# Where a kernel's zero fills are issued: all 32 in one attention block instead of 15, 15 and 2

### What is the reference?

```python
def first_block(...):
    mod = cond @ w_ada[l] + b_ada[l]
    h = rms_norm(x, g_pre_mix[l]) * (1.0 + sc1) + sh1
    proj = h @ w_in[l]
    y_mla = mla_attention(...)      # 8 heads, full causal attention
    y_dsa = dsa_attention(...)      # 8 heads, the 128 keys that an index score selects
    mix = jnp.concatenate([y_mla, y_dsa], axis=-1) @ w_o[l]
    x = x + gt1 * rms_norm(mix, g_post_mix[l])
    h2 = rms_norm(x, g_pre_ffn[l]) * (1.0 + sc2) + sh2
    ffn = moe_ffn(h2, ...)          # 32 experts, 4 per token
    x = x + gt2 * rms_norm(ffn, g_post_ffn[l])
```

### Which lines change?

`mla_stages` no longer passes `aside` to its attention block, `dsa_stages` passes it as it is, and `zero_later_blocks` loops over all 32 experts by itself. The call in the routing block is gone; the waits behind it stay.

```diff
-def mla_stages(core, proj, y, hT, cos, sin, W, prepare, aside):
+def mla_stages(core, proj, y, hT, cos, sin, W, prepare):
...
-        attention_stage(core, units, QK1 ** -0.5, prepare, aside=lambda pool: aside(pool, range(15)))
+        attention_stage(core, units, QK1 ** -0.5, prepare)
...
-        attention_stage(core, units, HD ** -0.5, alibi, aside=lambda pool: aside(pool, range(15, 30)))
+        attention_stage(core, units, HD ** -0.5, alibi, aside=aside)
...
-    def zero_later_blocks(self, pool, experts):
+    def zero_later_blocks(self, pool):
...
-        for e in experts:
+        for e in range(E):
...
         @block.gpsimd
         def _(pool):
-            moe.zero_later_blocks(pool, range(30, E))
             pool.wait_ge(*moe.zeroed(16 * E))
```

More of the change, by code:

```diff
@@ L1072, in first_mixer @@
             index_stages(core, proj, sel)
-            mla_stages(core, proj, y, hT, cos, sin, W, selection(core, sel, best), aside)
+            mla_stages(core, proj, y, hT, cos, sin, W, selection(core, sel, best))
             dsa_stages(core, proj, y, hT, posf, W, sel, aside)
```

### What did one profiled run look like?

The page is one execution under the profiler, slowest core; times in us unless marked ns, Lnnn a source line. Parts: engine busy times, 40 slices in busy tenths (PEclk is TensorE's granted clock), DMA queues, the critical chain, the costliest instruction groups (busy, mean ns, idle before and its releaser), DMA issues. The chain is left out here.

```text
span 3277.0 us, 41278 instructions
## 1 busy us (share of the span) xinstructions
PE 2931.9 (89%) x13577; PEld 2322.9 (71%) x13577; DVE 2191.4 (67%) x3087; ACT 1620.0 (49%) x2103; POOL 113.4 (3%) x130
## 2 busy tenths in 40 slices
PE   6766798359999999999999688899999998899998
PEld 5554566348888888888888476568888775578887
DVE  6536853559999999999999655554444464554444
ACT  5322232158888888888888333433233324332232
POOL 0001010100000000000000200000000000000000
PEclk9877558579999999999999799999999999999999
DMA  9303480369999999999999621123233321133232
GB/s 351 135 19 124 168 289 0 148 217 374 383 386 390 382 384 391 385 382 390 389 379 383 224 85 51 33 84 108 80 102 103 122 65 32 46 116 97 82 99 90
DMA packets 275542, 660.94 MB, mean 202 GB/s; under 512 B 21870, under 2 KB 114302, under 8 KB 275419
## 3 DMA queue, kind: packets, MB, share of 16 engines
q1 hardware_dynamic: 245986, 549.20, 45.2%
q0 software_dynamic: 22592, 87.45, 7.4%
q10 hardware_dynamic: 6840, 22.65, 1.7%
HBM read 583.65 MB, written 75.58 MB: 201 GB/s over the span
## 5 line engine op out<-in xcount | busy, mean ns | idle before, releaser
L1194 DVE TENSOR_TENSOR weights_low<-pieces,weights_high 128x1024 fp32r<-128x1024 f32 x768 | 891.1, 1217 | 72.8 <-ACT weights_high L1187 63.3
L1187 ACT ACTIVATE weights_high<-pieces 128x1024 fp32r<-128x1024 f32 x768 | 804.8, 1061 | 202.8 <-PE banks L373 202.1
L371 PE MATMUL banks<-weights_high,xT_high 128*128 128x512 f32 x1024 | 403.2, 394 | 1.3 <-DVE weights_low L1194 1.3
L372 PE MATMUL banks<-weights_low,xT_high 128*128 128x512 f32 x1024 | 399.7, 390 | 0.0
L373 PE MATMUL banks<-weights_high,xT_low 128*128 128x512 f32 x1024 | 399.6, 390 | 0.0
L1810 ACT ACTIVATE weights_high<-pieces 128x1024 fp32r<-128x1024 f32 x192 | 200.7, 1053 | 322.8 <-DMA pieces<-in_w_up 249.6
L1814 DVE TENSOR_TENSOR weights_low<-pieces,weights_high 128x1024 fp32r<-128x1024 f32 x192 | 233.4, 1222 | 128.8 <-ACT weights_high L1810 128.0
L371 PE MATMUL banks<-hT_high,weights_high 128*128 128x512 f32 x704 | 282.5, 401 | 2.8 <-DVE hT_low L2836 2.8
L372 PE MATMUL banks<-hT_low,weights_high 128*128 128x512 f32 x704 | 274.9, 390 | 0.0
L373 PE MATMUL banks<-hT_high,weights_low 128*128 128x512 f32 x704 | 274.6, 390 | 0.0
L371 PEld LDWEIGHTS banks<-weights_high,xT_high 128*128 128x128 f32 x1024 | 192.9, 188 | 52.9 <-issue 13.6
(11 more groups left out here) (426 smaller groups left out, 4714.1 us busy)
## 6 DMA issues: line engine op xcount, KB each, us to landing
pieces<-in_w_mlp SPq DMA_DIRECT2D x768, 512.0 KB, 7.5
expert_out<-mask POOLq DMA_DIRECT2D x32, 1536.0 KB, 31.5
pieces<-in_w_up SPq DMA_DIRECT2D x64, 512.0 KB, 3.9
pieces<-in_w_down SPq DMA_DIRECT2D x64, 512.0 KB, 3.4
pieces<-in_w_in SPq DMA_DIRECT2D x56, 512.0 KB, 4.9
pieces<-in_w_ada SPq DMA_DIRECT2D x48, 512.0 KB, 6.2
expert_out<-y ACTq DMA_DIRECT2D x32, 512.0 KB, 7.6
pieces<-in_w_out SPq DMA_DIRECT2D x16, 512.0 KB, 4.0
```

The costliest lines, as they stand in the source:

```text
L371: nc.tensor.matmul(out, a[0], b[0], start=start, stop=False)
L372: nc.tensor.matmul(out, a[0], b[1], start=False, stop=False)
L1187: self.core.nc.scalar.activation(self.hi[:, c % E_PARTS, :], self.raw[:, c % E_RAW, :], ACT.Copy).then_inc(self.high.sem, 1)
L1194: self.core.nc.vector.tensor_tensor(self.lo[:, c % E_PARTS, :], self.raw[:, c % E_RAW, :], self.hi[:, c % E_PARTS, :], ALU.subtract).then_ ...
```

### How long did it take before?

| what | us |
|---|---|
| median of three runs | 3279.46 |
| profiled execution, its own time | 3278.8 |
| span of that execution, first to last instruction | 3277.0 |
| block of MLA attention | about 297 to 396 |
| block of DSA attention | about 413 to 510 |
| transposes and product with w_o | about 510 to 566 |
| residual, norm, router loads | about 566 to 607 |
| routing block | about 607 to 667 |
| expert loop and all that follows | from about 667 |

### What was predicted before the run?

DVE bounds MLA attention, PE at its lower clock DSA attention; POOL's drain then sets the barrier. 49.3 + 0 + 0 + 0 + 0.2 = 49.5 us, giving 3329.0 us, range 3324 to 3336.

### Faster or slower?

New time over old: 1.016, so slower.

The changed kernel takes 3335.4 us, the median of four executions, against 3279.1 for the kernel before beside it. One of the four was disturbed: it took 3943.8 us at a mean granted clock of 0.716 (0.912 in the others), and without it the median is 3334.3 (3323.3 to 3336.5). The ratio, without it, is 1.016 with a 95% interval of 1.0131 to 1.0188. In five more executions it was 3335.2 (3332.2 to 3340.2) against 3279.2, ratio 1.0171 (1.0154 to 1.0188). So the change costs 55 to 56 us, where 49.5 were forecast. 3335.4 lies inside the stated range of 3324 to 3336 by 0.6 us, 3334.3 by 1.7. The profiled execution took 3333.9 us with a span of 3332.0, 55.1 us more than that of before.

A forecast was written before the change was run, and what follows sets the result against it.

The forecast's parts named there:

- The place, the sign and what the drain does: End of DSA attention, line 545: POOL's drain holds the barrier until its fills have landed; kernel slower by 49.5 us.
- the slack of 26.6 us: DSA attention in the kernel before: POOL is ready at 483.4 us, the barrier opens at 510.0.
- The added fills: DSA attention: 17 more fills at 4.41 us each, 74.9 us, move the drain's end to 559.2; path 49.3 us longer.
- the second rival: POOL's queue takes only some number of fills; the last 17 go singly at 6.9 us each: 3371 us, chance 5%.
- The 0.9 us that I had added for a lag growing with the queue: End of the fills: some DMA engines finish later than others, 0 to 1.6 us more, taken about midway.
- The drain's length: POOL's drain at line 545: starts at 434 us and lasts some 125 us, to 559, in place of 64.
- The sign that I named for the reader: Profile after: line 545 has one long POOL drain of some 125 us.
- The traffic: DSA attention under fills over all its 97 us: matmul 1138 ns against 1126, 1%, 0.3 us, swallowed, so 0.
- MLA attention and routing: Blocks that lose fills: 0 gained in each, with bounds of 0.3 us for MLA attention and 1.7 us for routing.
- The clock behind the barrier: PE arrives idle at transposes and w_o product, which may run longer at the lower clock: +0.2 us, bounds -1.7 and +2.
- The upper bound of the term: Added fills: all 70.2 us from first issue to drain end taken as proportional, 4.68 us a fill, 53.1 us.
- the last 1.6 us: Upper end of the range, put at +57 where the bounds gave +55.4, as a longer queue could be slower.

The follow-up runs named there:

- The run with the late 15 fills: Kernel before, with POOL waiting for the scores of the 25th of 32 units ahead of its 15 fills in DSA attention: 3309.8 us, ratio 1.0089.
- the kernels with 20, 24 and 30 fills: Kernel before with 20, 24 or 30 of its 32 fills in DSA attention (12, 8, 0 in MLA attention): 3279.4, 3298.4, 3325.5 us.
- the kernel with 16 fills: Kernel before with 15 fills in MLA attention, 16 in DSA attention, 1 in the routing block: 3275.3 us in one execution.

### Why the prediction came out as it did

- **The place, the sign and what the drain does** were right: POOL's drain at line 545 waits for the fills that POOL has issued, the barrier waits for POOL, and the slack of 26.6 us is all that stood between. The run with the late 15 fills shows the drain holding the barrier alone. That the issues' busy time of 13 us says nothing of the 70 us that follow also held.
- **The added fills** are the mis-sized term: 49.3 us forecast, 54.4 measured. The step that failed is the second half of the second rival: "A queue that is merely full costs nothing, since POOL refills while 15 are flowing". POOL does not refill. It waits until the queue is empty. So the 32 fills are three streams, not one, and each further one brings its own start, half-rate tail and acknowledgement. One stream by the forecast's rate is 70.2 + 74.9 = 145.1 us, and 151.1 were measured, so each of the two added pauses costs 3.0 us. By the same sum the one pause of the kernels with 20, 24 and 30 fills costs 2.9, 3.0 and 4.2 us. The 0.9 us that I had added for a lag growing with the queue belongs to this term and was a guess at the wrong thing.
- **The second rival** had seen that 15 in flight was the most on record, but priced what lies beyond wrongly, as single fills of 6.9 us each (+42 us). Batches cost 6 us.
- **The drain's length** was to be 125 us and is 10.4, because POOL sat in its own issues for most of the time. The sign that I named for the reader would have misled; the barrier's opening, line 545's last semaphore, was the number to name.
- **The traffic** costs nothing where it comes in. The attention matmul with 512 columns in the changed kernel, from 486 to 499 us and under full traffic:

```profile
L557 PE MATMUL banks<-hT 64*128 64x512 f32 x6 | 6.2, 1138 | 0.0
```

  In the same 13 us of the kernel before, with 1 GB/s, six of them took 1138 ns as well. The 1126 of the earlier trace rows is the mean of those six and of one record of 1.06 us at 497.3, so the 1% that the prediction read there is no effect of traffic.
- **The end of attention** came 2.6 us earlier behind the first issue (DVE's drain starts 93.8 us behind it, 96.4 before). PE's last 24 matmuls of line 574 took 2.79 us, at a granted clock of 1.00 from 505 us on, and 5.22 us before, at 0.50. This goes with the execution and not with the fills: the kernel with 16 fills had 1.00 from 504 us on, and the one with 30 had 0.50 to the end. It is hidden under POOL's wait.
- **MLA attention and routing** gained nothing, as forecast: MLA attention ran from 298 to 397.4, and from routing's first matmul to the first scatter it is 33.1 us in both (663.11 to 696.21, and 607.70 to 640.78).
- **The clock behind the barrier** was to cost 0.2 us; the rest of the program is 0.4 us shorter. Zero within what can be told. The transposes did not stay at the lower level: the granted clock was 0.50 from 566 to 568 us, 0.55 to 570 and 1.00 to 572, so it rose about 4 us in, as before. The fall came later than the prediction has it. In the kernel before PE stood still from 516 to 520 us at 1.00, and 0.50 is granted from 522 to 524, when PE was at work again; after the change it is the same from 572 to 580.
- **The range** held the median narrowly, and in part by luck. The upper bound of the term took a batch's 70.2 us as proportional, 53.1 us, and the measured 54.4 is beyond it. All upper bounds together gave +55.4, which is about what was measured (+55 to +56), although the other terms came out at nothing. What kept the median inside was the room left for those terms and the last 1.6 us, added because a longer queue could be slower.
- The Trainium skill's formula (page "DMA: Bandwidth & Descriptors", section "Anatomy of one DMA — SWDGE (gpsimd) path") gave an estimated 117.4 us for one stream of 32 fills. The nearest case here is the one with 4 KB pieces, in one group: 132.8 us to the barrier, at 398 GB/s. With 1.5 KB pieces it is 357 GB/s. Neither reaches 436 GB/s.

No version here beats the kernel before. Its fills are under cover wherever they stand, and with 12 and 20 the time is the same, so there was nothing to gain by moving them. A kernel without any fill was not tried.

### What carries over to other kernels?

A DMA that is issued "aside" is free only until its issuer must reach the end of its block. Before moving more of them into one place, ask the trace for the line at which that block ends and look for the issuer's DRAIN: for DMAs of POOL the time from its end to the last engine's arrival is the whole budget. For DMAs of SP it is the end of its issues that counts. And count the pieces of what is queued, not only the bytes: on POOL's queue long rows cost less twice over, as more bytes fit before a pause, and they flow faster.

### What did the runs show of the hardware?

- POOL's queue held at most 15,872 pieces (31 DMAs of 512). Behind a batch that did not fit further it took nothing until all had landed: 56.8 us of POOL's time behind 13 us of issue, and 2.9 to 4.2 us of lost transfer time for each restart.
- POOL's DRAIN lasts until its DMAs have landed, 63.9 us behind 15 fills. Behind a wait that had seen all 32 fills land it still took 2.7 us, and 34 ns in a block without fills. SP's lasted 0.4 us at most with fills under way.
- SP's queue refills as fills leave, but keeps SP's sequencer for it: 128.6 us for 32 fills. The same 32 issues are 28 us of busy time on POOL.
- From SBUF zeros to HBM one core moved about 304 GB/s in a full stretch with pieces of 768 bytes, 357 with 1.5 KB and 398 with 4 KB, all issued by POOL. Issued by SP, the pieces of 1.5 KB flowed at 366 (416 to 505 us), so the issuer has a share in the rate. The first is this row of the trace with short pieces:

```profile
420.00:440.00 20.00, 20.00 (x63) 13.49 (x62) 13.02 (x61) 8.12 (x32) 4.66 (x5) 0.50 1.00 304
```
